# Moving the first four weight loads of a fused decoder layer from SyncE's DMA queue to ScalarE's

### Which function is being tuned?

```python
h = rms_norm(x, attn_norm[l])
proj = h @ w_in[l]                       # latent q, latent kv, window q/k/v, memory q, 3 gates
...                                      # o_mla (latent attention), o_swa (window of 128)
mn = rms_norm(mem, mem_norm[l])          # mem: 256 tokens
kvm = (mn @ w_mem_kv[l]).reshape(mem.shape[0], MEM_LEN, 2, MEM_HEADS, MEM_HD)
o_mem = mem_attention(q_m, kvm[:, :, 0], kvm[:, :, 1])
y = g0 * (o_mla @ w_o_mla[l]) + g1 * (o_swa @ w_o_swa[l]) + g2 * (o_mem @ w_o_mem[l])
x = x + y @ w_out[l]
h = rms_norm(x, mlp_norm[l])
x = x + jnp.square(jax.nn.relu(h @ w_up[l])) @ w_down[l]
return rms_norm(x, final_norm)
```

### What does the change do?

The two quarters of half 0, half 1 and half 2 are issued by ScalarE, behind its three small loads, on its own queue. SP keeps `gm`, `tab`, half 3 and all that follows. `load_half` moves out of the SP block and takes the queue as an argument. Semaphores, destinations and sizes are the same.

```diff
+        def load_half(queue, n):
+
+            src = a[PANELS[n // 2]][n % 2]
+            queue.dma_start(ring[:, HPANEL * n:HPANEL * n + src.shape[-1]], src).then_inc(half_in[n], 16)
+
         @block.sync
         def _(sp):
-            def load_half(n):
-                ...
             for j, at in enumerate((slice(0, middle), slice(middle, GM + KD * M))):
                 sp.dma_start(gm[:, at], a["gm"][:, at]).then_inc(mem_in[j], 16)
 
-            for j, landed in enumerate((half_in[0], quarter_in)):
-                at = slice(HPANEL // 2 * j, HPANEL // 2 * j + HPANEL // 2)
-                sp.dma_start(ring[:, at], a["w_mk"][0][:, at]).then_inc(landed, 16)
-            load_half(1)
-            load_half(2)
             sp.dma_start(tab, a["tab"]).then_inc(tab_in, 16)
-            load_half(3)
+            load_half(sp, 3)
             for j in range(2):
                 sp.dma_start(xT[:, 4 * j:4 * j + 4, :], a["xT"][:, 4 * j:4 * j + 4, :]).then_inc(x_in[j], 16)
-            load_half(4)
-            load_half(5)
+            load_half(sp, 4)
+            load_half(sp, 5)
...
         @block.scalar
         def _(act):
             act.dma_start(rel[0:BUCKETS + 1, :], a["rel"]).then_inc(rel_in, 16)
             act.dma_start(seen[0:1, :], a["seen"]).then_inc(rel_in, 16)
             act.dma_start(hot[0:BUCKETS + 1, :], a["hot"]).then_inc(rel_in, 16)
+            for j, landed in enumerate((half_in[0], quarter_in)):
+                at = slice(HPANEL // 2 * j, HPANEL // 2 * j + HPANEL // 2)
+                act.dma_start(ring[:, at], a["w_mk"][0][:, at]).then_inc(landed, 16)
+            load_half(act, 1)
+            load_half(act, 2)
```

More of the change, by code:

```diff
@@ L322, in hybrid_layer @@
         block = ctx.enter_context(nc.Block())
+        def load_half(queue, n):
+            src = a[PANELS[n // 2]][n % 2]
+            queue.dma_start(ring[:, HPANEL * n:HPANEL * n + src.shape[-1]], src).then_inc(half_in[n], 16)
         @block.sync
         def _(sp):
-            def load_half(n):
-                src = a[PANELS[n // 2]][n % 2]
-                sp.dma_start(ring[:, HPANEL * n:HPANEL * n + src.shape[-1]], src).then_inc(half_in[n], 16)
             def load(n):
```

### What did one profiled run look like?

The page is one execution under the profiler, slowest core; times in us unless marked ns, Lnnn a source line. Parts: engine busy times, 40 slices in busy tenths (PEclk is TensorE's granted clock), DMA queues, the critical chain, the costliest instruction groups (busy, mean ns, idle before and its releaser), DMA issues.

```text
span 229.9 us, 2586 instructions; the slowest of 8 cores (227.9 to 230.0 us)
## 1 busy us (share of the span) xinstructions
PE 215.9 (94%) x1073; PEld 113.3 (49%) x1073; DVE 67.8 (29%) x131; ACT 55.5 (24%) x111; POOL 5.4 (2%) x12
## 2 busy tenths in 40 slices
PE   7999999999899999999999979999899999997871
PEld 7799988998333744556533323323233333332230
DVE  0378589925311575336220020201100010010001
ACT  3467399603201251215210110200101001001001
POOL 1000100010200000000000000000000000000000
PEclk9999999999998888888888888888888888888887
DMA  6999999999999999999999999999999999999941
GB/s 152 297 306 342 324 341 351 303 348 325 351 331 339 336 342 339 325 345 339 345 329 334 342 344 341 348 341 348 335 345 344 348 345 318 329 342 335 307 156 46
DMA packets 9908, 73.31 MB, mean 319 GB/s; under 512 B 1264, under 2 KB 2201, under 8 KB 3370
## 3 DMA queue, kind: packets, MB, share of 16 engines
q1 hardware_dynamic: 9648, 72.98, 95.1%
q10 hardware_dynamic: 250, 0.18, 0.2%
HBM read 72.88 MB, written 0.27 MB: 318 GB/s over the span
## 4 chain that ended last, share of the span: by engine, by line
PE 76%; DMA 20%; DVE 1%; issue 1%; ACT 1%; POOL 0%; POOLq 0%; DVEq 0%
PE ps L421 39%; DMA ring<-w_down 14%; DMA ring<-w_q 6%; PE ps L441 5%; PE ps L443 5%; PE ps L442 5%; PE ps L478 3%; PE ps L485 2%; PE ps L435 2%; PE ps L747 2%; PE ps L733 1%; PE ps L692 1%; PE ps L623 1%; PE ps L614 1%; PE ps L456 1%
## 5 line engine op out<-in xcount | busy, mean ns | idle before, releaser
L421 PE MATMUL ps<-ring,h2T 128*64 128x512 f32 x128 | 34.8, 703 | 0.3 <-issue 0.3
L421 PE MATMUL ps<-ring,own 128*64 128x512 f32 x128 | 33.2, 664 | 0.8 <-DMA ring<-w_q 0.8
L421 PE MATMUL ps<-ring,uT 128*64 128x512 f32 x96 | 26.3, 702 | 2.0 <-DMA ring<-w_down 1.3
L421 PEld LDWEIGHTS ps<-ring,h2T 128*64 128x64 f32 x128 | 10.1, 156 | 21.3 <-issue 21.3
L421 PEld LDWEIGHTS ps<-ring,own 128*64 128x64 f32 x128 | 9.1, 147 | 18.2 <-issue 17.3
L1274 DVE TENSOR_SCALAR u<-ps,rs 128x512 f32<-128x512 f32 x4 | 3.0, 751 | 48.7 <-PE ps L421 48.7
L421 PEld LDWEIGHTS ps<-ring,uT 128*64 128x64 f32 x96 | 7.6, 156 | 18.8 <-issue 14.7
L996 ACT ACTIVATE uT<-ps 128x512 f32<-128x512 f32 x4 | 2.4, 597 | 58.6 <-PE ps L806 58.6
L1022 DVE TENSOR_TENSOR w_lo<-ring,w_hi 128x1024 fp32r<-128x1024 f32 (+1 forms) x12 | 13.4, 1154 | 6.4 <-ACT w_hi L854 6.4
L854 ACT ACTIVATE w_hi<-ring 128x1024 fp32r<-128x1024 f32 (+1 forms) x12 | 11.5, 998 | 10.3 <-PE ps L443 5.3
L421 PE MATMUL ps<-ring,oT 128*64 128x512 f32 x48 | 13.3, 705 | 0.5 <-issue 0.5
(11 more groups left out here) (223 smaller groups left out, 270.0 us busy)
## 6 DMA issues: line engine op xcount, KB each, us to landing
ring<-w_up SPq DMA_DIRECT2D x16, 1024.0 KB, 22.1
ring<-w_down SPq DMA_DIRECT2D x15, 1024.0 KB, 23.2
ring<-w_gate SPq DMA_DIRECT2D x6, 2048.0 KB, 25.2
ring<-w_o SPq DMA_DIRECT2D x3, 2048.0 KB, 33.3
ring<-w_q SPq DMA_DIRECT2D x2, 2048.0 KB, 17.6
ring<-w_out SPq DMA_DIRECT2D x2, 2048.0 KB, 29.7
ring<-w_mv SPq DMA_DIRECT2D x2, 1024.0 KB, 16.7
xT<-xT SPq DMA_DIRECT2D x2, 1024.0 KB, 21.3
```

The lines of the kernel that those rows point to most:

```text
L421: ins = pe.matmul(acc[TOK * half:TOK * half + TOK, :], act_of(k), w[:, k, HALF * half:HALF * half + HALF], start=first and k == 0, stop=la ...
```

### How fast was the old version?

| what | value |
|---|---|
| median of 3 runs | 231.15 us (230.66 to 231.4) |
| the profiled execution: own time, span of its slowest core | 231.95 us, 229.9 us |
| spans of cores 0 to 7 | 228.7, 228.4, 227.9, 228.8, 230.0, 229.9, 228.6, 229.3 us |
| granted clock, cores 0 to 3 | 0.999, 0.994, 0.999, 0.988 |
| granted clock, cores 4 to 7 | 0.866, 0.870, 0.999, 0.998 |
| TensorE busy on core 4 | 215.9 us (94%) |
| VectorE, ScalarE busy | 67.8 us, 55.5 us |
| DMA moved by one core | 73.31 MB, mean 319 GB/s |
| share of the DMA time on queue q1 (SP) and q10 (ScalarE) | 95.1%, 0.2% |

### Did it help?

The edit cost 1.7% of the run time.

The changed kernel takes 235.5 us (median of 6 runs, 234.49 to 236.08) against 231.09 us (230.66 to 232.19) for the kernel before: a ratio of 1.0168, 95% interval 1.0137 to 1.0198. It is slower by 4.4 us where I had forecast 0.6 us faster. Some executions of any kernel on all 8 cores fall into a slower state; the ratios are taken without them, while the medians contain them, so a ratio is not always the quotient of two medians.

What follows compares the result with a forecast made beforehand. The prediction took the DMA weight stream and nearly always busy TensorE as bounds, with gain only from filling the stream sooner: 231.15 - 0.6, about 230.5 us, 8 times in 10 between 229.1 and 232.4 us.

Steps and rivals of the forecast that it cites:

- The first quarter may land 1 to 3 us earlier on its own queue: Head of the compute chain: `w_mk`'s first quarter shares the engines with `gm` instead of queuing behind it, landing 1 to 3 us earlier.
- A second queue fills the stream sooner: First 12 us of the DMA stream: earlier issue and interleaving recover some of the start-up shortfall, worth 0.6 us.
- The eighth of 5.0 us: First 12 us: 1.69 MB short of the full rate are 5.0 us; an eighth, 0.6 us, was estimated to come back.
- The end follows the last bytes: End of the kernel: TensorE still waits 4.4 us for `w_down`, so the weight stream, 216.3 us at 339 GB/s, sets the end.
- 4.4 us of slack in the waits for `w_down`: TensorE's waits near the end on core 4, 3.1 + 1.3 us, taken as slack against a delay of 2 to 6 us.
- The strongest counter-case: Head: SP's later loads delay halves 1 and 2, holding TensorE 2 to 6 us; 1.5 us shows, 232.6 us; no own chance.

### Why was the prediction wrong?

The main cause is that later loads overtake urgent ones. While all loads stood in SP's queue, the engines worked through them in the order of their use. With the first panel and half of the value panel on ScalarE's queue, SP's `w_mv`, `xT` and `w_kv` ran beside them. Half 1 of `w_mk` landed at 25.3 us instead of 14.6 us on core 6. The core had then moved 7.1 MB, for a load that needs 3.2 MB with all that is used before it; before, it was 3.7 MB. When SP was made to wait for the first quarter before it issued the later loads, and nothing else was altered, the loss of 1.68% shrank to 0.14% (-0.05 to 0.33%). The late head, 6.7 us at the median core, then broke the stream of weights near 55 us, for 3.0 us on core 6.

Step by step:

- *The first quarter may land 1 to 3 us earlier on its own queue, and so the head is shortened.* This is the step that failed. ScalarE could use the quarter 2.9 us later on core 4 (14.55 us against 11.67 us), and the sums of the memory's squares, the end of the head, began at 33.4 us instead of 26.7 us (medians of the cores). I counted only `gm` as its competitor, 1 MB that had stood ahead of it anyway. I did not count the megabytes that had stood behind it and now stood beside it. With the two quarters alone moved to ScalarE's queue the kernel took 1.69% more. The Trainium skill, "DMA: Bandwidth & Descriptors", section "Queues, rings and completion order", says that each DMA engine takes turns between the queues that have work. The runs agree in kind: with the urgent loads left on SP and the others put on ScalarE, half 1 still took 19.0 us from issue to landing instead of 12.0 us (core 6).
- *A second queue fills the stream sooner, worth 0.6 us.* It did not: the cores moved 2.63 MB in the first 12 us against 2.62 MB (means; on core 4 2.29 MB against 2.38 MB). The eighth of 5.0 us that I counted on, the only term of the sum, came from no row, and the runs show nothing of it. The same page of the Trainium skill, section "Issuing engines are not separate DMA queues", says that issuing from several engines saves only time on the issuing engine; these two numbers agree.
- *The end follows the last bytes.* Right for the cores at full clock, and it is why the loss shows even there: core 0 still had 20.7 us of waits for `w_down` and `w_up`, and its span is 231.5 us where it was 228.7 us. But I took the unbroken stream as given. It depends on the head: SP may issue the next panels only after the memory's sums and then after the sums of `x`. These came at 54.3 us instead of 46.1 us on core 6. SP issued its next load at 55.33 us, when the engines had moved all that was queued: 16 GB/s between 54 and 56 us, and 3.0 us of stream lost in the gap.
- *4.4 us of slack in the waits for `w_down` absorb a late head.* These waits do absorb lateness of TensorE, but not missing bytes. After the change core 6, at a clock of 0.856, waited 1.1 us for `w_down` in all, so most of that slack was used up, and its span was still 233.6 us, against 230.0 us for a core at 0.866 before. The strongest counter-case that I named had the mechanism, halves 1 and 2 held up by SP's later loads, but it took the head to be at most 6 us late where it was 6.7 us, and it subtracted the slack and knew no hole: 1.5 us, where 4.4 us were measured. With all loads on their old queue, and ScalarE alone made to start its high parts later, so that the memory's sums came at 34.5 us instead of 26.7 us, the kernel took 2.18% more, and the hole was there too.

The granted clock fell to 0.76 between 18 and 24 us on core 4, behind waits of TensorE. This is not the cause: core 2, whose clock stayed at 1.00 through the head, was as late as the others (sums at 33.49 us), and with matmuls put into the waits the clock stayed at 1.00 on four cores while the kernel was no faster (ratio 1.0199 against the kernel before).

What the hole alone costs can be estimated from the cores at full clock. Between 46 and 64 us core 0 moved (343 - 282) GB/s times 18 us = 1.1 MB less than before, which are 3.2 us at 339 GB/s, and its span is 2.8 us longer; on core 4 it was 0.36 MB or 1.1 us, and its span of 229.2 us is within those of the full-clock cores before (227.9 to 229.3 us). Core 6, the slowest, lacked 1.1 MB too. So some 3 of the 4.4 us are the hole, by this estimate, and the rest is slack that the cores at a low clock no longer had.

Two things stay open. Why the first quarter lands later on ScalarE's queue than on SP's, when the other queue is busy in both (ready at 11.7 to 15.6 us over the cores after the change, at 9.0 to 13.0 us with the queues exchanged), was not separated from what differs besides: its neighbours on the same queue and its later issue. And the shares of the hole and of the lost slack are this estimate only; no run had one without the other.

### What carries over to other kernels?

When a stream saturates the DMA engines, its one queue is also its priority: put a load on a second queue only if nothing that may come later is already piled up on the first, or hold that back until the first urgent piece has landed. Release it while the urgent queue still has bytes under way: released behind the first 512 KB, with up to 2.5 MB of urgent loads still to come, the later loads cost nothing that was measured; released behind the first 2 MB, they cost 0.65%.

Before counting slack in a late wait, look for the gates, the waits by which the issuing engine lets the next load go: here a head 7 us late became a hole in the stream 20 us further on, and slack in TensorE's waits does not bring back bytes that were not moved.

### What did the runs show of the hardware?

- With 3 MB of urgent loads on one queue and the rest on the other, the total rate of the first 12 us was the same (2.63 against 2.62 MB, means of eight cores), and the order of arrival changed: 512 KB needed 15.2 us instead of 9.7 us from issue to landing, and the 1 MB behind them 22.1 us instead of 12.0 us (core 6).
- Seven issues instead of three delay an engine's own first work: ScalarE's table load began at 4.2 to 5.8 us instead of 2.0 us. One issue of a large load took 0.3 to 2 us of the issuing engine.
- When one queue has little left and the other is released late, the engines run dry in between: with SP held until 16.81 us the engines of core 4 moved 82 GB/s between 18 and 20 us, and with SP held until 11.21 us they moved 317 GB/s between 16 and 20 us.
- Behind a hole some cores catch up: cores 1 and 4 moved up to 434 and 442 GB/s in 2 us, where the mean of a full stream was 339 GB/s, while core 0 moved at most 360 GB/s up to 62 us. Why is open.
- The granted clock fell behind waits of TensorE on six of the eight cores after the change, to 0.50 to 0.55 in the lowest stretch of 2 us of each between 18 and 28 us, and was back at 1.00 from 28 us on; core 3 had a fall near 14 us before the change as well as after. It costs where no later load hides it: with all of `w_mk` landed, matmuls started every 0.21 us at the low clock and every 0.12 us at the full one.
